# A home of its own for the first expert's down weights, and down loads that wait one expert longer

## The chip, the cores and the metric

The kernel runs on one core of one Trainium2 chip. A core has TensorE (PE, with PEld for its weight loads), VectorE (DVE), ScalarE (ACT), GpSimd (POOL) and SyncE (SP); here SP does no arithmetic and issues most of the loads. The metric is the device time of the program in microseconds; before the change the median of three runs is 556.16 us (553.88 to 557.66).

## The reference

One layer of a decoder trunk for 256 prompt tokens and 64 sample tokens, 320 tokens of width 1024 together, everything in float32. A wide projection, a pooling branch, a differential attention branch, their merge and a LayerNorm come first. The change lies in the mixture of experts that follows, 4 groups of 8 experts, two experts chosen per token:

```python
for g in range(N_EXPERT_GROUPS):
    h = jax.nn.silu(jnp.einsum('nd,edf->nef', xt, w_gate[g])) * jnp.einsum('nd,edf->nef', xt, w_up[g])
    y = y + jnp.einsum('nef,efd->nd', h * comb[:, g, :, None], w_down[g])
x2 = layer_norm(DEEPNORM_ALPHA * x1 + y, ln2_g, ln2_b)
x3 = layer_norm(DEEPNORM_ALPHA * x2 + sigmoid(x2 @ w_ple_gate + b) * (p @ w_ple), ln3_g, ln3_b)
```

Each of the 32 experts has three matrices of 1 MB (gate 1024x256, up 1024x256, down 256x1024), so 96 MB are read in all.

## The kernel before

The kernel is written engine by engine: each engine has a program of its own in a fixed order, and semaphores with explicit counts order the engines against one another. No planner moves anything.

The routing sorts the 640 (token, expert) pairs by expert; every expert then takes a window of 64 sorted rows. In what follows the experts are numbered 1 to 32, in the order in which PE takes them, and `pair(n)` means gate and up weights of expert n, `down(n)` its down weights. (The code counts from 0: `load_pair(0)` is pair(1).) PE's work on expert n:

- `gate_up` (matmuls at L2050): needs pair(n) and the picked rows `xg`; it ends with `main["gu"]` at n.
- `turn_hidden` (L2056), then `down` (L2063): needs down(n) and `hT`; it ends with `main["y"]` at n. `down` of expert n runs after `gate_up` of expert n+1, so PE's order is gate_up(n+1), down(n), gate_up(n+2), down(n+1).
- `turn_result` (L2070) transposes an earlier result, which DVE then weights and puts into `YsT` (L1394).

The weights pass through `ring`, 12 slots of 1 MB in SBUF, three for each expert: expert n uses slots 3*((n-1)%4), +1 (pair) and +2 (down). A slot is loaded again when its user is done. All of these loads are issued by SP, one after the other, in the order of its program, and each wait of SP stands in front of all that SP issues behind it. The output projection's weights lie in slots 2 to 5 until `wo_ps` reaches 6, so the first burst of expert loads starts there: pair(2), down(1), pair(3), down(2), pair(4), down(3), down(4), with pair(1) loaded earlier. Then SP waits for gate_up(1), loads pair(5), and goes through a loop:

```python
with sp.Fori(0, EARLY // 4 - 1) as i:
    for j in range(4):
        sp.wait_ge(main["gu"], i * 4 + (j + 2))
        load_again(3 * ((j + 1) % 4), wg_d, KD, i * 4 + (j + 5))
        load_again(3 * ((j + 1) % 4) + 1, wu_d, KD, i * 4 + (j + 5))
        sp.wait_ge(main["y"], i * 4 + (j + 1))
        load_again(3 * j + 2, wd_d, 2, i * 4 + (j + 4))
```

In numbers from 1: for n = 2, 3, ...: wait gu(n), load pair(n+4), wait y(n-1), load down(n+3). The last loads, from pair(30) on, are written out (L488 to L493), and the four pieces of `w_ple_gate` follow them into the slots (the slots 0 to 3).

PE runs experts 1 to 8 written out (`first_experts`); inside its eighth step, before down(7), it also gathers the second half of the sorted rows (`other_half`, L1992) and turns four results. Experts 9 to 28 run in a loop of four, then PE makes two embedding products (L1956), then experts 29 to 32, written out. DVE computes the weights of the sorted rows in `slot_weights` (L1431 to L1434), between its work for experts 2 and 3, in the buffers `CT` and `weighted` of the arena.

Of the kernel before, what the change touches and what calls it, by code (L numbers as in the profile page):

```python
# [14 lines left out]
P = 128  # L15
D = 1024
# [4 lines left out]
TILES = 3  # L21
# [6 lines left out]
EXPERTS, EG, EE, FF = 32, 4, 8, 256  # L28
# [4 lines left out]
PLE = 256  # L33
# [6 lines left out]
UNIT = 2048  # L40
RING = 12
# [5 lines left out]
U_EXPERT = 24  # L47
EARLY = EXPERTS - 4
# [7 lines left out]
def slot_of(i):  # L56

    if i < U_BRANCH:
        return i % FRONT
    if i < U_EXPERT:  # L60
        return (4, 5, 0, 1, 2, 3, 4, 5)[i - U_BRANCH]
    return i % RING


def turn_of(i):

    return sum(slot_of(m) == slot_of(i) for m in range(i + 1))
# [48 lines left out]
def hybrid_step(nc, a):  # L116

    ctx = ExitStack()
    with ctx:
# [3 lines left out]
        def sem(name):  # L123
            return ctx.enter_context(nc.semaphore(name))
# [3 lines left out]
        ring = fixed("ring", [P, RING, UNIT])  # L128
# [10 lines left out]
        def rounded(name, off, shape):  # L139

            return nc.alloc_sbuf_tensor_at(name, shape, F32R, offset=ARENA + off)
# [5 lines left out]
        def at(off, shape, dt=F32):  # L147

            n = int(np.prod(shape[1:]))
            v = arena[:, off // 4:off // 4 + n]  # L150
            if dt != F32:
                v = v.bitcast(dt)
            if len(shape) == 3:
                v = v.rearrange("p (a b) -> p a b", a=shape[1])
            if len(shape) == 4:
                v = v.rearrange("p (a b c) -> p a b c", a=shape[1], b=shape[2])
            return v
# [35 lines left out]
        w_grp = at(48384, [P, GROUPS, P])  # L193
# [20 lines left out]
        XsT = at(38912, [P, KD, SORTED])  # L214
        PT = rounded("permutation", 61440, [P, TILES, PAIRS])

        x_part = [rounded(f"x_part{n}", off, [P, D]) for n, off in enumerate((0, 4096, 76800, 80896, 16384))]
        CT = at(69120, [P, PAIRS])
        YsT = at(61440, [P, KD, SORTED])
        p_tm = at(85248, [P, TILES, PLE])  # L220
        xg = at(88064, [P, 2, KD * WIN])
        weighted = at(71680, [P, PAIRS])
        iota = at(92160, [P, PAIRS])
# [3 lines left out]
        pT = at(22528, [P, 2, T])  # L227
        sig, gg, hh = (at(25088 + 512 * i, [P, P]) for i in range(3))
        hT = at(8448, [P, P])
        y_s = at(85248, [P, 512])  # L230
        parked = {n: at(off, [P, 512]) for n, off in ((1, 74240), (2, 71680), (3, 20480), (4, 36864), (5, 85248), (6, 20480), (7, 85248))}

        yj_high = rounded("yj_high", 38912, [P, 5, D])
        yj_low = [nc.alloc_sbuf_tensor_at(f"yj_low{n}", [P, D], F32R, offset=off) for n, off in enumerate(
# [58 lines left out]
        iota32 = cst[:, C_IOTA:C_IOTA + 32]  # L293


        w_in_slot = [sem(f"w_in_slot{i}") for i in range(RING)]
        x_here = [sem("x_here0"), sem("x_here1")]
        ident_here, cst_here, vec_here, grp_here = map(sem, ("ident_here", "cst_here", "vec_here", "grp_here"))
        wgrp_here = sem("wgrp_here")
        pages_here, vec_zero, ones_set, qbd_zero = map(sem, ("pages_here", "vec_zero", "ones_set", "qbd_zero"))  # L300
        xt_ps, xh_set, xl_set, wh_set, wl_set = map(sem, ("xt_ps", "xh_set", "xl_set", "wh_set", "wl_set"))
        vec_ps, col_set, lam_ps, lam_exp = map(sem, ("vec_ps", "col_set", "lam_ps", "lam_exp"))
# [13 lines left out]
        x2_here, ln1_here, wo_ps, wo_used = map(sem, ("x2_here", "ln1_here", "wo_ps", "wo_used"))  # L316
# [10 lines left out]
        main = {n: sem("main_" + n) for n in steps}  # L327
# [16 lines left out]
        wd_d = a["w_down"].rearrange("l g e (p k) d -> (l g e) p k d", p=P)  # L344
# [5 lines left out]
        pp_d = a["p_prompt"].rearrange("l b (t p) d -> p (l b t) d", p=P)  # L350
        ps_d = a["p_sample"].rearrange("l s t d -> (l s t) d")

        def unit(slot, k):
            return ring[:, slot, :].rearrange("p (k n) -> p k n", k=k)

        def grouped(v):

# [63 lines left out]
        def _(sp):  # L421
# [12 lines left out]
            def load(i, src, k):  # L434

                before = [m for m in range(i) if slot_of(m) == slot_of(i)]
                if before:
                    wait_used(before[-1])
                elif i >= U_BRANCH:
                    sp.wait_ge(br_ps, KD)  # L440
                sp.dma_start(unit(slot_of(i), k), src).then_inc(w_in_slot[slot_of(i)], 16)
# [24 lines left out]
            def load_pair(e):  # L466
                load(U_EXPERT + 3 * e, wg_d[e], KD)
                load(U_EXPERT + 3 * e + 1, wu_d[e], KD)

            def load_down(e):  # L470
                load(U_EXPERT + 3 * e + 2, wd_d[e], 2)

            def load_again(slot, w, k, expert):
                src = w[bass.ds(expert, 1), :, :, :].rearrange("o p k n -> p (o k) n")
                sp.dma_start(unit(slot, k), src).then_inc(w_in_slot[slot], 16)

            load_pair(0)
            for e in range(1, 4):
                load_pair(e)
                load_down(e - 1)  # L480
            load_down(3)
            load_pair(4)
            with sp.Fori(0, EARLY // 4 - 1) as i:
                for j in range(4):
                    sp.wait_ge(main["gu"], i * 4 + (j + 2))
                    load_again(3 * ((j + 1) % 4), wg_d, KD, i * 4 + (j + 5))
                    load_again(3 * ((j + 1) % 4) + 1, wu_d, KD, i * 4 + (j + 5))
                    sp.wait_ge(main["y"], i * 4 + (j + 1))  # L488
                    load_again(3 * j + 2, wd_d, 2, i * 4 + (j + 4))
            for e in range(EARLY + 1, EXPERTS):  # L490
                load_pair(e)
                load_down(e - 1)
            load_down(EXPERTS - 1)  # L493
            for c in range(4):
                load(U_GATE + c, pg_d[c], KD)

# [42 lines left out]
        def _(pool):  # L539
# [31 lines left out]
            pool.memset(lvP[0][:, :, 0:15], 0.0).then_inc(pre_zero, 1)  # L571
            pool.wait_ge(pre_zero, 1)
            pool.wait_ge(kt_v, SEQS)
            pool.dma_start(w_grp[:], a["w_pool_grp"].rearrange("l g c e -> c (l g) e")).then_inc(wgrp_here, 16)
            pool.wait_ge(spv_ps, SEQS)
            pool.wait_ge(z_out, U_JOBS + 4)
            pool.wait_ge(st_set, 2)
            for n in range(1, 5):
                src, dst, step, g = level(n - 1), level(n), 2 ** (n - 1), n - 1
# [38 lines left out]
            for n in GATE_POOL:  # L618
                c, k = gate_piece(n)
# [364 lines left out]
        def _(dve):  # L984
# [325 lines left out]
                link(V.tensor_reduce(idx[:, :], cand[:], AX.X, ALU.min))  # L1310

            dve.wait_ge(rt_ps, 1)
            dve.wait_ge(grp_here, 32)
            lp = bank[6][:, 0:108].rearrange("p (t n) -> p t n", t=3)
            V.tensor_tensor(logits[:, 0:2, :], lp[:, 0:2, :], br_row[:, :].unsqueeze(1).to_broadcast([P, 2, 36]), ALU.add)
            link(V.tensor_tensor(logits[0:64, 2, :], lp[0:64, 2, :], br_row[0:64, :], ALU.add))
# [61 lines left out]
            off = bank[6][:, 128:160]  # L1378
# [45 lines left out]

            def slot_weights():

                for t in range(TILES):
                    r = ROWS[t]
                    for pos, c in ((pos1, c1), (pos2, c2)):
                        if t == 0 and pos is pos1:  # L1430
                            link(V.tensor_scalar(CT[:, :], iota[:, :], pos[:, 0:1], c[:, 0:1], ALU.is_equal, ALU.mult))  # L1431
                            continue
                        link(V.tensor_scalar(weighted[0:r, :], iota[0:r, :], pos[0:r, t:t + 1], c[0:r, t:t + 1], ALU.is_equal, ALU.mult))
                        last = V.tensor_tensor(CT[0:r, :], CT[0:r, :], weighted[0:r, :], ALU.add)  # L1434
                        if t < 2 or pos is pos1:
                            link(last)
                last.then_inc(ct_set, 1)
                dve.wait_ge(ct_set, 1)
                link(V.memset(slot_weight[:, PAIRS:SORTED], 0.0))
# [177 lines left out]
        def _(pe):  # L1617
# [268 lines left out]
            for h in range(H):  # L1886
                mm(bank[2 + h][:, 0:T], ones[32 * h:32 * h + 1, :], rs[32 * h:32 * h + 1, :], start=True, stop=True).then_inc(ms_ps, 1)
            z_job(29)
            pe.wait_ge(wgrp_here, 16)
            pe.wait_ge(ya_set, 1)  # L1890
            for g in range(GROUPS):
                pe.wait_ge(d_set, g + 1)
# [7 lines left out]
            for n in range(KD):  # L1900
                j = Z_JOBS + n
# [213 lines left out]
            def in_turn(more):  # L2115

                def here(j, r):
                    slot = 3 * j + r if j >= 0 else RING - 1
                    pe.wait_ge(w_in_slot[slot], more + 16 * (turn_of(U_EXPERT + slot) - (j < 0)))
                return here  # L2120

            def late(j, r):
# [106 lines left out]
```

## Time and profile before

| | us |
|---|---|
| median of three runs | 556.16 (553.88 to 557.66) |
| the profiled execution, its own time | 558.13 |
| span of its trace | 556.5 |
| PE busy | 522.5 (94%) |
| DVE busy | 287.5 (52%) |
| ACT busy | 189.7 (34%) |
| loads of the experts' weights, median from issue to landing | 14.2 (gate), 16.3 (up), 17.7 (down) |

All times in the text are counted from the start of the span. The span and 1.6 us outside it make the profiled execution's own time, which is 1.97 us above the median of the runs. A load is not an engine's busy time: its issue stands in the timeline of SP's queue (SPq), and its duration is told as the time from issue to landing.

### The profile page before, as it was taken

The page shows a single profiled execution, that of the slowest core. Times are in us where ns is not written, and L with a number is a line of the kernel's source. Part 1 is how long each engine was busy: PE and PEld are TensorE (multiplying, and loading weights), DVE is VectorE, ACT ScalarE, POOL GpSimd, SP SyncE. Part 2 cuts the span into 40 slices and gives each one's busy share as a digit, 9 for nine tenths or more (in the row PEclk, how much of TensorE's full clock was granted, in tenths as well). Part 3 has the DMA queues.
Part 4 walks back from the last instruction along what each step waited for, and adds up shares of the span by engine and source line. Part 5 has one row for each costly group of instructions (what it writes and reads, how often), then busy time and mean ns, then how long its engine had stood idle before and what let it go on. Part 6 is the DMA issues. An engine that isn't in the chain of part 4 may idle for free.

```text
span 556.5 us, 9662 instructions
## 1 busy us (share of the span) xinstructions
PE 522.5 (94%) x3685; PEld 400.3 (72%) x3685; DVE 287.5 (52%) x615; ACT 189.7 (34%) x366; POOL 64.9 (12%) x91
## 2 busy tenths in 40 slices
PE   7999989999999999999999999999988899979992
PEld 7999878888899998767555666656545546466771
DVE  3543866555475797676831232223222213468877
ACT  4445664444364361172111311111111121354433
POOL 2000012322351530000000000000000000033010
PEclk9999999999999999979999999999999999979997
DMA  8998455755231980097799999999999999990201
GB/s 264 380 349 263 123 167 201 251 205 172 100 129 26 323 296 21 29 423 303 306 424 421 400 403 423 423 422 421 421 422 422 422 420 421 377 317 7 57 39 57
DMA packets 48796, 153.72 MB, mean 276 GB/s; under 512 B 3376, under 2 KB 28149, under 8 KB 36336
## 3 DMA queue, kind: packets, MB, share of 16 engines
q1 hardware_dynamic: 43778, 138.25, 64.6%
q0 software_dynamic: 3936, 12.60, 7.1%
q10 hardware_dynamic: 1046, 2.37, 1.3%
q8 instruction: 24, 0.39, 0.3%
q14 instruction: 12, 0.10, 0.1%
HBM read 150.43 MB, written 2.90 MB: 276 GB/s over the span
## 4 chain that ended last, share of the span: by engine, by line
PE 74%; DMA 11%; DVE 8%; ACT 3%; issue 2%; POOL 2%; SPq 1%; DVEq 0%; ACTq 0%; POOLq 0%
PE bank L1716 19%; PE bank L2050 17%; DMA ring<-in_w_up_dram 9%; PE bank L2063 8%; PE bank L1659 4%; PE bank L1910 3%; PE bank L1992 2%; PE bank L2170 2%; PE bank L1676 2%; PE bank L1956 2%; PE bank L2070 2%; PE bank L1771 1%; DMA vec<-in_lam_k_dram 1%; PE bank L2056 1%; DVE arena L1239 1%
## 5 line engine op out<-in xcount | busy, mean ns | idle before, releaser
L2050 PE MATMUL bank<-ring,arena 128*64 128x256 f32 x1024 | 122.3, 388 | 6.5 <-DMA ring<-in_w_up_dram 6.5
L2050 PEld LDWEIGHTS bank<-ring,arena 128*64 128x64 f32 x1024 | 83.7, 135 | 51.8 <-issue 20.3
L1716 PE MATMUL bank<-x_high,w_high 128*128 128x320 f32 x248 | 79.3, 320 | 0.0
L1716 PE MATMUL bank<-x_low,w_high 128*128 128x320 f32 x248 | 76.7, 309 | 0.0
L1716 PE MATMUL bank<-x_high,w_low 128*128 128x320 f32 x248 | 76.5, 308 | 0.0
L1394 DVE TENSOR_TENSOR arena<-bank,arena 128x512 f32 x32 | 22.1, 692 | 104.9 <-PE bank L2070 101.2
L2063 PE MATMUL bank<-ring,arena 128*64 128x512 f32 x256 | 62.0, 601 | 2.9 <-ACT arena L888 2.7
L1014 DVE TENSOR_TENSOR w_low<-ring,w_high 128x1024 fp32r<-128x1024 f32 x32 | 40.2, 1260 | 32.9 <-ACT w_high L653 32.9
L1716 PEld LDWEIGHTS bank<-x_high,w_high 128*128 128x128 f32 x248 | 46.6, 188 | 2.4 <-issue 2.3
L1716 PEld LDWEIGHTS bank<-x_low,w_high 128*128 128x128 f32 x248 | 46.7, 188 | 0.1
L1716 PEld LDWEIGHTS bank<-x_high,w_low 128*128 128x128 f32 x248 | 46.6, 188 | 0.0
L888 ACT COPY arena<-bank 128x128 f32<-128x128 f32 x32 | 8.5, 267 | 110.4 <-PE bank L2056 110.4
L892 ACT COPY arena<-bank 128x512 f32<-128x512 f32 x32 | 18.8, 586 | 61.3 <-PE bank L2063 56.6
L621 POOL TENSOR_TENSOR gw_low<-ring,gw_high 128x1024 fp32r<-128x1024 f32 x4 | 9.5, 2378 | 247.2 <-ACT gw_high L929 247.2
L2063 PEld LDWEIGHTS bank<-ring,arena 128*64 128x64 f32 x256 | 18.1, 136 | 25.8 <-issue 25.8
L653 ACT CAST w_high<-ring 128x1024 fp32r<-128x1024 f32 x32 | 33.0, 1040 | 1.4 <-DMA ring<-in_w_in_dram 1.4
L1382 DVE COPY arena<-arena 128x512 f32 (+1 forms) x32 | 13.7, 427 | 27.4 <-issue 16.2
L1387 DVE TENSOR_TENSOR arena<-bank,arena 128x128 f32<-128x128 f32 x32 | 9.3, 291 | 22.9 <-ACT arena L883 18.5
L681 ACT ACTIVATE arena<-bank,col 128x320 f32<-128x320 f32 x16 | 8.4, 528 | 33.5 <-PE bank L1716 33.5
L2070 PE MATMUL bank<-cst,arena 128*128 128x128 f32 x128 | 18.6, 273 | 1.2 <-ACT arena L892 1.2
L552 POOL DMA_DIRECT2D arena<-in_cache_k_dram x16 | 8.6, 539 | 81.7 <-issue 81.7
L1659 PE MATMUL bank<-gw_high,x_high 128*128 128x512 f32 x48 | 16.9, 396 | 0.0
(326 smaller groups left out, 893.6 us busy)
## 6 DMA issues: line engine op xcount, KB each, us to landing
ring<-in_w_gate_dram SPq DMA_DIRECT2D x32, 1024.0 KB, 14.2
ring<-in_w_up_dram SPq DMA_DIRECT2D x32, 1024.0 KB, 16.3
ring<-in_w_down_dram SPq DMA_DIRECT2D x32, 1024.0 KB, 17.7
ring<-in_w_in_dram SPq DMA_DIRECT2D x16, 1024.0 KB, 11.3
arena<-in_cache_k_dram POOLq DMA_DIRECT2D x16, 256.0 KB, 3.7
arena<-in_cache_v_dram POOLq DMA_DIRECT2D x16, 256.0 KB, 3.6
ring<-in_w_o_dram SPq DMA_DIRECT2D x4, 1024.0 KB, 10.8
ring<-in_w_ple_gate_dram SPq DMA_DIRECT2D x4, 1024.0 KB, 17.0
```

The costliest lines, as they stand in the source:

```text
L653: nc.scalar.copy(w_high[:, j % 4], unit(slot_of(j // 2), KD)[:, :, P * (j % 2):P * (j % 2 + 1)]).then_inc(wh_set, 1)
L892: nc.scalar.copy(dst[:], bank[3][:, :]).then_inc(q["ys"], 1)
L1014: V.tensor_tensor(w_low[:, j % 4], unit(slot_of(j // 2), KD)[:, :, P * (j % 2):P * (j % 2 + 1)], w_high[:, j % 4].bitcast(F32), ALU.subtra ...
L1382: V.tensor_copy(xg[:, b, :].rearrange("p (k n) -> p k n", k=KD), XsT[:, :, bass.ds(place, WIN)]).then_inc(done, 1)
L1394: V.tensor_tensor(YsT[:, :, bass.ds(place, WIN)].rearrange("p (d c) n -> p c d n", d=2), b[:, :].rearrange("p (c d n) -> p c d n", c=4, d= ...
L1659: last = mm(b[0:x.shape[1], :].rearrange("p (s n) -> p s n", n=256), x, w[:, 2 * hf:2 * hf + 2, k, :], start=(n == 0), stop=(n == len(prod ...
L1676: last = mm(bank[4 + c // 2][:, 256 * (c % 2):256 * (c % 2) + 256], x, w[:, c, k, :], start=(n == 0), stop=(n == len(products) - 1))
L1716: last = mm(bank[j % 2][:, 0:T], w[:, j % 4, k, :], x[:, k, :], start=(k == n == 0), stop=(k == KD - 1 and n == 2))
L1910: last = mm(bank[2 * w + n % 2][:, 0:T], wp[:, j % 4, 4 * w + k, :], yp_[:, k, :], start=(k == m == 0), stop=(k == 3 and m == 2))
L2050: last = mm(b[WIN * f:WIN * (f + 1), 0:256].rearrange("p (s n) -> p s n", s=2), x[:, WIN * k:WIN * (k + 1)], w[:, :, k, f, :], start=(k == ...
L2063: last = mm(bank[3][WIN * d:WIN * (d + 1), :], hT[:, WIN * f:WIN * (f + 1)], unit(slot, 2)[:, f, 512 * d:512 * (d + 1)], start=(f == 0), s ...
L2070: last = nc.tensor.transpose(b[:, P * c:P * (c + 1)], src[:, P * c:P * (c + 1)], ident)
```

## The change

Down weights of expert 1 get a buffer of their own, `first_down` at 69120 of the arena; it is called slot 12 (`RING`) and has a thirteenth semaphore. Slot 2 is thereby free in the first burst, and down(5) is loaded into it there, at the end of the burst. In the loop and after it, the down loads move by one expert: for n = 2, 3, ...: wait gu(n), load pair(n+4), wait y(n), load down(n+4). The last loads become pair(30), down(30), pair(31), pair(32), down(31), down(32). As `first_down` lies over `CT` and `weighted`, DVE's `slot_weights` waits for y(1). Some buffers of the arena move by a few hundred bytes (`x_part`, `p_tm`, `y_s`, `parked`), and the semaphore of `w_grp` is merged with that of the router's biases, `grp_here` (waits for 48 in place of 16 and 32), so the number of semaphores is unchanged.

```diff
-    return i % RING
+    return RING if i == U_EXPERT + 2 else i % RING
...
+        first_down = at(69120, [P, UNIT])
+
         def unit(slot, k):
-            return ring[:, slot, :].rearrange("p (k n) -> p k n", k=k)
+            return (first_down if slot == RING else ring[:, slot, :]).rearrange("p (k n) -> p k n", k=k)
...
                 before = [m for m in range(i) if slot_of(m) == slot_of(i)]
-                if before:
+                if i == U_EXPERT + 2:
+                    sp.wait_ge(wo_ps, 6)
+                elif before:
                     wait_used(before[-1])
...
             load_down(3)
+            load_down(4)
             load_pair(4)
...
-                    sp.wait_ge(main["y"], i * 4 + (j + 1))
-                    load_again(3 * j + 2, wd_d, 2, i * 4 + (j + 4))
-            for e in range(EARLY + 1, EXPERTS):
-                load_pair(e)
-                load_down(e - 1)
-            load_down(EXPERTS - 1)
+                    sp.wait_ge(main["y"], i * 4 + (j + 2))
+                    load_again(3 * ((j + 1) % 4) + 2, wd_d, 2, i * 4 + (j + 5))
+            load_pair(EARLY + 1)
+            load_down(EARLY + 1)
+            load_pair(EARLY + 2)
+            load_pair(EARLY + 3)
+            load_down(EARLY + 2)
+            load_down(EARLY + 3)
...
             def slot_weights():
 
+                dve.wait_ge(main["y"], 1)
```

SP's program from the end of the first burst into the loop, before the change (`in_w_gate`, `in_w_up`, `in_w_down` are the three matrices of an expert; `main_gu` and `main_y` are the semaphores of gate_up and down):

```order
L441 DMA ring<-in_w_down_dram 128x2048 [waits br_ps] x2
L441 DMA ring<-in_w_gate_dram 128x2048 [waits main_gu]
L441 DMA ring<-in_w_up_dram 128x2048 [waits main_gu]
L483 UNCONDITIONAL_BRANCH
L483 ISA
L475 ISA [waits main_gu]
L475 DMA ring<-in_w_gate_dram 128x2048
L475 DMA ring<-in_w_up_dram 128x2048
L488 REGISTER_ALU
L475 ISA [waits main_y]
L475 DMA ring<-in_w_down_dram 128x2048
```

A third down load now ends the burst, in SP's program after the change, and the loop's order of kinds stays as it was while the count that `main_y` waits for is one higher:

```order
L444 DMA ring<-in_w_down_dram 128x2048 [waits br_ps] x2
L444 DMA ring<-in_w_down_dram 128x2048 [waits wo_ps]
L444 DMA ring<-in_w_gate_dram 128x2048 [waits main_gu]
L444 DMA ring<-in_w_up_dram 128x2048 [waits main_gu]
L487 UNCONDITIONAL_BRANCH
L487 ISA
L478 ISA [waits main_gu]
L478 DMA ring<-in_w_gate_dram 128x2048
L478 DMA ring<-in_w_up_dram 128x2048
L478 DMA ring<-in_w_down_dram 128x2048 [waits main_y]
```

The moved down load stands one place later against PE's work, not against SP's own gate and up loads. On DVE, the pick of the rows for expert 4 is followed by `slot_weights`, before the change:

```order
L1382 COPY arena<-arena 128x512
L1431 TENSOR_SCALAR arena<-arena,small 128x640
L1433 TENSOR_SCALAR arena<-arena,small 128x640 [waits chain_v]
L1434 TENSOR_TENSOR arena<-arena 128x640 [waits chain_v]
L1433 TENSOR_SCALAR arena<-arena,small 128x640 [waits chain_v]
```

After the change the same place on DVE reads:

```order
L1388 COPY arena<-arena 128x512
L1438 TENSOR_SCALAR arena<-arena,small 128x640 [waits main_y]
L1440 TENSOR_SCALAR arena<-arena,small 128x640 [waits chain_v]
L1441 TENSOR_TENSOR arena<-arena 128x640 [waits chain_v]
L1440 TENSOR_SCALAR arena<-arena,small 128x640 [waits chain_v]
```

Only the wait of the first instruction is new there; nothing moved.

## Rows read from the trace of the kernel before

**Rows 1.** The page: DMA share in tenths, GB/s, 40 slices of the span.

```profile
DMA  8998455755231980097799999999999999990201
GB/s 264 380 349 263 123 167 201 251 205 172 100 129 26 323 296 21 29 423 303 306 424 421 400 403 423 423 422 421 421 422 422 422 420 421 377 317 7 57 39 57
```

**Rows 2.** Waits of PE, 395 to 450: total us, times, longest.

```profile
PE bank L2050 <- DMA ring<-in_w_up_dram: 6.5, 7, 1.0
```

**Rows 3.** Chain that ended last, experts 11, 12 and 28: start, us, what.

```profile
332.33 3.62 PE bank L2050 x32
...
338.59 3.62 PE bank L2050 x32
...
421.36 25.24 DMA ring<-in_w_up_dram
...
446.74 3.85 PE bank L2050 x32
...
453.22 3.78 PE bank L1956 x12
```

**Rows 4.** Stretches: engines' busy us, then granted clock, DMA share, GB/s.

```profile
260.50:266.50 6.00, 6.00 (x53) 4.14 (x54) 2.94 (x20) 1.95 (x4) 0.00 (x0) 1.00 0.03 8
280.00:318.00 38.00, 35.70 (x253) 23.67 (x251) 7.80 (x21) 9.43 (x25) 0.00 (x0) 1.00 1.01 419
318.00:319.00 1.00, 1.00 (x6) 0.34 (x6) 0.27 (x1) 0.00 (x0) 0.00 (x0) 1.00 0.52 205
330.00:400.00 70.00, 69.87 (x503) 42.74 (x503) 19.19 (x45) 11.79 (x35) 0.00 (x0) 1.00 1.01 422
400.00:446.70 46.70, 40.19 (x276) 22.19 (x272) 11.39 (x28) 6.78 (x19) 0.00 (x0) 1.00 1.01 422
```

**Rows 5.** SP's timeline, start, us: gate(5), down(5), gate(7), down(6).

```profile
265.79 0.33 SPq L441 DMA_DIRECT2D ring<-in_w_gate_dram  x1
...
272.19 0.33 SPq L475 DMA_DIRECT2D ring<-in_w_down_dram  x1
275.82 0.33 SPq L475 DMA_DIRECT2D ring<-in_w_gate_dram  x1
...
278.31 0.33 SPq L475 DMA_DIRECT2D ring<-in_w_down_dram  x1
```

**Rows 6.** SP's timeline: up(11), down(10), pair(12), down(11).

```profile
301.31 0.38 SPq L475 DMA_DIRECT2D ring<-in_w_up_dram  x1
303.38 0.33 SPq L475 DMA_DIRECT2D ring<-in_w_down_dram  x1
316.98 0.33 SPq L475 DMA_DIRECT2D ring<-in_w_gate_dram  x1
317.45 0.33 SPq L475 DMA_DIRECT2D ring<-in_w_up_dram  x1
319.83 0.33 SPq L475 DMA_DIRECT2D ring<-in_w_down_dram  x1
```

**Rows 7.** Landing (last number, us) of loads issued 265.79, 269.57, 301.31, 316.98, 317.45.

```profile
ring<-in_w_gate_dram SPq DMA_DIRECT2D x1, 1024.0 KB, 4.8
...
ring<-in_w_gate_dram SPq DMA_DIRECT2D x1, 1024.0 KB, 7.7
...
ring<-in_w_up_dram SPq DMA_DIRECT2D x1, 1024.0 KB, 16.0
...
ring<-in_w_gate_dram SPq DMA_DIRECT2D x1, 1024.0 KB, 5.3
...
ring<-in_w_up_dram SPq DMA_DIRECT2D x1, 1024.0 KB, 8.2
```

**Rows 8.** DVE's and PE's timeline around y(1): pick, slot_weights; down(1).

```profile
271.70 0.43 DVE L1382 COPY arena<-arena 128x512 f32 x1 [0.46 <-issue]
272.04 0.61 DVE L1431 TENSOR_SCALAR arena<-arena,small 128x640 f32<-128x640 f32 x1
...
270.08 1.94 PE L2063 MATMUL bank<-ring,arena 128*64 128x512 f32 x8 [0.45 <-ACT arena L888]
```

More of the change, by code:

```diff
@@ L215, in hybrid_step @@
         PT = rounded("permutation", 61440, [P, TILES, PAIRS])
-        x_part = [rounded(f"x_part{n}", off, [P, D]) for n, off in enumerate((0, 4096, 76800, 80896, 16384))]
+        x_part = [rounded(f"x_part{n}", off, [P, D]) for n, off in enumerate((0, 4096, 77312, 81408, 16384))]
         CT = at(69120, [P, PAIRS])
         YsT = at(61440, [P, KD, SORTED])
-        p_tm = at(85248, [P, TILES, PLE])
+        p_tm = at(88064, [P, TILES, PLE])
         xg = at(88064, [P, 2, KD * WIN])
@@ L229, in hybrid_step @@
         hT = at(8448, [P, P])
-        y_s = at(85248, [P, 512])
-        parked = {n: at(off, [P, 512]) for n, off in ((1, 74240), (2, 71680), (3, 20480), (4, 36864), (5, 85248), (6, 20480), (7, 85248))}
+        y_s = at(85504, [P, 512])
+        parked = {n: at(off, [P, 512]) for n, off in ((1, 74240), (2, 71680), (3, 20480), (4, 36864), (5, 85504), (6, 20480), (7, 85504))}
         yj_high = rounded("yj_high", 38912, [P, 5, D])
@@ L293, in hybrid_step @@
         iota32 = cst[:, C_IOTA:C_IOTA + 32]
-        w_in_slot = [sem(f"w_in_slot{i}") for i in range(RING)]
+        w_in_slot = [sem(f"w_in_slot{i}") for i in range(RING + 1)]
         x_here = [sem("x_here0"), sem("x_here1")]
         ident_here, cst_here, vec_here, grp_here = map(sem, ("ident_here", "cst_here", "vec_here", "grp_here"))
-        wgrp_here = sem("wgrp_here")
         pages_here, vec_zero, ones_set, qbd_zero = map(sem, ("pages_here", "vec_zero", "ones_set", "qbd_zero"))
@@ L573, in _ @@
             pool.wait_ge(kt_v, SEQS)
-            pool.dma_start(w_grp[:], a["w_pool_grp"].rearrange("l g c e -> c (l g) e")).then_inc(wgrp_here, 16)
+            pool.dma_start(w_grp[:], a["w_pool_grp"].rearrange("l g c e -> c (l g) e")).then_inc(grp_here, 16)
             pool.wait_ge(spv_ps, SEQS)
@@ L1312, in _ @@
             dve.wait_ge(rt_ps, 1)
-            dve.wait_ge(grp_here, 32)
+            dve.wait_ge(grp_here, 48)
             lp = bank[6][:, 0:108].rearrange("p (t n) -> p t n", t=3)
@@ L1888, in _ @@
             z_job(29)
-            pe.wait_ge(wgrp_here, 16)
+            pe.wait_ge(grp_here, 48)
             pe.wait_ge(ya_set, 1)
@@ L2118, in here @@
                     slot = 3 * j + r if j >= 0 else RING - 1
-                    pe.wait_ge(w_in_slot[slot], more + 16 * (turn_of(U_EXPERT + slot) - (j < 0)))
+                    pe.wait_ge(w_in_slot[slot], more + 16 * (turn_of(U_EXPERT + RING + slot) - 1 - (j < 0)))
                 return here
```

## Prediction

> **What bounds the kernel now.** I read the page's slices first. From slice 17 on the DMA engines are full almost without a break, at 420 GB/s and more, and just before lie two nearly empty slices and a gap [rows 1]. So the experts are a race between the stream of weights and PE. The stretches give the stream's pace: 421 to 422 GB/s, which is 2.49 us for a load of 1 MB (1.0486 MB over 0.4215 MB per us) and 7.47 us for the three of an expert [rows 4]. The chain gives PE's pace: gate_up of expert 11 at 332.33 and of expert 12 at 338.59, 6.26 us an expert [rows 3]. PE is faster by 1.2 us an expert, so it eats up its lead; near the end of the loop it waits for up weights, 7 times for 6.5 us in all, and for nothing else from the ring [rows 2]. The last such wait ends with up(28) at 446.6, and gate_up(28) starts at 446.74; behind it PE has two embedding products of 3.78 us [rows 3], and after those it doesn't wait for a weight again. The end of the kernel therefore moves with the landing of up(28), one for one, and the question is when that lands.
>
> **The extra load in the burst.** The stream stands still from 260.5 to 266.5 (share 0.03) [rows 4], since SP has nothing that it may issue until gate_up(1). Down(5) now goes there, 2.49 us of transfer inside a hole of 6 us: it costs nothing, and takes one load out of the stream behind the hole. What does up(28) gain by it? Count what stands ahead of up(n) in SP's order behind the hole. Before: pairs 5 to n, downs 5 to n-2. After: pairs 5 to n, downs 6 to n-1. The loads are as many. Each iteration now brings the down weights of the next expert in the place of those that were taken out, and PE never waits for down weights. So up(28) gains nothing. Only from pair(32) on is a place gained, as the end of the list has down(30) ahead of pair(31) and no down between pairs 31 and 32; there PE doesn't wait. The gain of the burst on the path that sets the end is 0.
>
> **The later wait in the loop.** It is SP's program that stalls, and behind it stand all gate and up loads. Before, SP waited for gu(n), loaded pair(n+4), waited for y(n-1), which follows gu(n) at once in PE's order, and was ready for gu(n+1). After, it waits for y(n), which comes behind gate_up(n+1). So pair(n+5) is issued behind down(n+4) and only at y(n). Where the queue has work for more than that, this costs nothing. There are two places where it hasn't.
>
> First place, y(2). Before, down(5) went out at 272.19, pair(7) at 275.82 and down(6) at 278.31 [rows 5]; after, the first thing behind pair(6) goes out at 278.31. Gate(6) landed 7.7 us after 269.57, at 277.3 [rows 7], and up(6) 2.49 us behind, at 279.8. A load that finds the queue empty lands 4.8 to 5.3 us after its issue (those of 265.79 and 316.98) [rows 7], so down(6) lands at 283.1 to 283.6 in place of 282.3, and the stream is 0.8 to 1.3 us late.
>
> Second place, y(7). Between gate_up(7) and down(7) PE does the gather of the second half, so there is a long hole in the issues: down(10) at 303.38, then pair(12) at 316.98 and down(11) at 319.83 [rows 6]. Up(11), issued at 301.31, landed 16.0 us later at 317.3 [rows 7], and down(10) behind it; the new loads just met the end of the queue (share 0.52 from 318 to 319) [rows 4]. Before, gate(12) landed 5.3 us after 316.98 and up(12) 8.2 us after 317.45, at 325.65 [rows 7]. After, SP sits at y(7), which is the issue of 319.83. Down(10) has gone out ahead of pair(11) and up(11) ends at 318.1 to 318.6 with the delay of the first place; then the queue is empty until 319.83, so that the first delay is absorbed here, and is not added. Then down(11) lands at 319.83 + 4.8 to 5.3 = 324.6 to 325.1, and up(12) two loads of 2.49 us later, at 329.6 to 330.1. Before, up(12) was 0.9 us later than its place behind gate(12) would have it (8.2 us after 317.45 is 3.4 us behind gate(12), not 2.5); if that is met again, it is 330.5 to 331.0. Against 325.65 the stream is late by 4.0 to 5.4 us. I take the middle, 4.7.
>
> The Trainium skill bears on this on its page "DMA: Bandwidth & Descriptors", in "Anatomy of one DMA — SWDGE (gpsimd) path": semaphores are waited for by the issuing sequencer, the DMA engines only consume their queues, and a transfer takes about 2.0 us and its bytes over 436 GB/s. For 1 MB that is 4.4 us alone and 2.4 in the stream, where the rows show 4.8 to 5.3 and 2.49 [rows 4, 7]; an estimate by the page would put up(12) at 329.0, 3.4 us late or 4.3 with the 0.9. The measured rows decide here.
>
> **From there to the end.** The stream is full from 330 to 446.7, at a share of 1.01 [rows 4], so nothing is caught up: each three loads are issued at y(n), every 6.26 us, for a transfer of 7.47. Up(12) has some 13 us of lead on gate_up(12) at 338.59, now 8.2. PE uses up 1.2 us of it an expert and so meets the stream 4 experts sooner, at gate_up(18) or so; the waits for up weights become 11 or so, of about 11.2 us in all in place of 6.5. Up(28) lands at 451.3. Behind it the order of the last loads is no worse: pairs 29 and 30 keep their places, pair(32) gains one, and the embedding products of 3.78 us cover the pace. The tail moves whole.
>
> **Small edits.** DVE's slot_weights now waits for y(1). Down(1) runs from 270.08 for 1.94 us, to 272.02, and the pick ahead of slot_weights is over at 272.1; slot_weights started at 272.04 [rows 8]. The wait is met when DVE comes to it: 0 to 0.1 us. Behind it on DVE stand the products of expert 3, which PE needs after gate_up(4); if the cover went, each us of delay would be a us on PE. The arena's offsets and the merged semaphore change no instruction's size; PE's wait for 48 covers the same load of `w_grp` as before and the two of the biases that are issued ahead of it on the same queue, so 0.
>
> **Sum.** 0 for the burst, 0 for the first place (absorbed), 4.7 for the second, 0 to 0.1 for the wait of DVE: +4.7 us. The profiled execution's span goes from 556.5 to 561.2, its own time from 558.13 to 562.8; as it was 1.97 above the median, the median goes from 556.16 to 560.9. This is 0.8% slower, just inside the 1% that a measurement of this kernel tells from no change.
>
> **The rivals.**
> *The second stall is worse.* A restart needn't take 5.3 us: gate(6), issued at 269.57 into a queue that had nearly run out, took 7.7 [rows 7]. If down(11) takes that, everything is 2.4 to 2.9 us later: +7.2, 563.4. For it speaks that row, the first with an address from a register after a pause; against it that 316.98 is such a load too, and after a real pause.
> *The stalls are hidden, no change.* If y(7) came early enough or the queue held work for longer, up(12) would be where it was: 556.2. Against it speaks that the queue ran dry at 318 even with pair(12) issued at 316.98. It would also be so if the lost places were made up behind 400, against the share of 1.01.
> *The freed place counts, faster.* The 2.49 us that were moved into the hole are taken from the whole stream, up(28) lands that much sooner, and PE waits 4.0 us instead of 6.5: 553.7. It decides for faster if the queue never runs out after the hole, so that only the number of bytes behind it matters, and if PE's wait at the end is for the last byte and not for up(28). For it speaks that the stream is the bound; against it the count above, since up(28) has as many loads ahead as before, and the wait is for up weights alone [rows 2].
>
> **How the numbers follow.** Forecast 0.69, worse stall 0.17, no change 0.10, faster 0.04. The predicted time is 560.9. The forecast's own band is 4.0 to 5.4 with 1.9 us of scatter of the median either way: 558 to 563. Leaving out the faster case, most of no change and a half of the worse stall, the range is 557.0 to 563.2. Slower by over 1% means over 561.7: most of the worse stall (0.14) and a quarter of the forecast (0.18), 0.32 in all. Faster by over 1% is under 550.6, which no case reaches by itself: 0.02. Within 1%: 0.66.
>
> **What would show it.** In the profile of the changed kernel: the hole before gate_up(1) shorter by 2.5 us; a pause of the DMA engines near 278 to 280 and a longer one, of 3 us or so, at 318 to 321.5; up(12) landing near 330; PE's waits for up weights from gate_up(18) on, 11 of them, 11 us in all; gate_up(28) starting at 451.4. The sum is wrong if up(12) lands by 327 or after 332, if slot_weights starts later than 272.3, or if the time between gate_up(28) and the end is not what it was.

## The result, and the profile after

The change makes the kernel slower by 0.7%: the median is 559.93 us (558.82 to 561.35, seven runs) against 556.44 beside it (553.88 to 558.83, with one disturbed run left out), a ratio of 1.0072 (95%: 1.0052 to 1.0091), or +4.0 us (2.9 to 5.1); the two medians as they stand are 3.5 apart. The profiled execution after the change took 560.57, with a span of 558.9.

The two spans differ by 2.4 us alone, since gate_up(1) started at 261.90 before and at 260.37 after. In the traces of all kernels here it starts anywhere from 259.79 to 262.00, those with the front of the kernel before as well as those with that of the changed one, so I don't count this to the change. In the trace before, a stretch ahead of it ran at a granted clock of 0.50 (busy us of PE, PEld, DVE, ACT, POOL, then granted clock, DMA share, GB/s):

```profile
240.00:245.00 5.00, 5.00 (x24) 3.66 (x24) 3.97 (x12) 4.80 (x7) 0.00 (x0) 0.50 1.02 429
```

From here on I count each trace from its own start of gate_up(1), and call that "on the common clock". Then gate_up(28) starts at 184.84 before and at 188.86 after, +4.0, and from there to the end of the span it is 109.8 and 109.7. All of the loss lies between gate_up(1) and gate_up(28).

PE's waits from 260 to 495 of the changed kernel (total us, times, longest), which answer to [rows 2]:

```profile
PE bank L2057 <- DMA ring<-in_w_up_dram: 9.6, 10, 1.0
```

PE's timeline after: the first wait for an up load, the last one, and the embedding products (start, us, group, in brackets the idle time ahead of it and its releaser):

```profile
382.09 3.84 PE L2057 MATMUL bank<-ring,arena 128*64 128x256 f32 x32 [0.97 <-DMA ring<-in_w_up_dram]
...
449.23 3.85 PE L2057 MATMUL bank<-ring,arena 128*64 128x256 f32 x32 [0.92 <-DMA ring<-in_w_up_dram]
...
455.65 3.85 PE L1963 MATMUL bank<-cst,arena 128*128 128x512 f32 x12
```

Ten waits stand in the place of seven, 9.6 us in the place of 6.5, and the last still ends with up(28). Where the delay comes from is seen in SP's timeline after (against [rows 5, 6]): down(6), gate(7); up(11); down(11), gate(12), up(12).

```profile
276.78 0.33 SPq L478 DMA_DIRECT2D ring<-in_w_down_dram  x1
277.39 0.33 SPq L478 DMA_DIRECT2D ring<-in_w_gate_dram  x1
...
302.86 0.38 SPq L478 DMA_DIRECT2D ring<-in_w_up_dram  x1
...
318.31 0.33 SPq L478 DMA_DIRECT2D ring<-in_w_down_dram  x1
318.89 0.33 SPq L478 DMA_DIRECT2D ring<-in_w_gate_dram  x1
319.37 0.33 SPq L478 DMA_DIRECT2D ring<-in_w_up_dram  x1
```

The landings of up(11) and of the last three (last number, us from the issue), against [rows 7]:

```profile
ring<-in_w_up_dram SPq DMA_DIRECT2D x1, 1024.0 KB, 14.9
ring<-in_w_down_dram SPq DMA_DIRECT2D x1, 1024.0 KB, 4.9
ring<-in_w_gate_dram SPq DMA_DIRECT2D x1, 1024.0 KB, 6.7
ring<-in_w_up_dram SPq DMA_DIRECT2D x1, 1024.0 KB, 9.1
```

And the stretches after, against [rows 4]: the hole at gate_up(1), the two pauses, and the stream behind them.

```profile
263.20:265.20 2.00, 2.00 (x22) 1.26 (x20) 1.20 (x6) 0.28 (x1) 0.00 (x0) 1.00 0.04 16
276.00:277.50 1.50, 1.50 (x14) 0.90 (x12) 1.43 (x3) 0.00 (x0) 0.00 (x0) 1.00 0.01 5
315.50:319.00 3.50, 3.50 (x25) 1.84 (x25) 1.38 (x2) 1.03 (x3) 0.00 (x0) 1.00 0.09 33
330.00:446.00 116.00, 107.16 (x760) 62.80 (x757) 28.05 (x67) 17.13 (x50) 0.00 (x0) 1.00 1.01 422
```

Down(5) lies in the hole as planned: some 2 us are left of its 6, of which down(5) took 2.5 and the earlier gate_up(1) 1.5. The queue runs dry at 276, until y(2) lets down(6) go, and again from 315.5, until y(7) lets down(11) go at 318.31. Pair(12) stands behind down(11); on the common clock it is issued at 58.52 in place of 55.08, and up(12) lands at 319.37 + 9.1 = 328.47, which is 68.1 in place of 63.75: +4.4. From there the stream is as full as before, and gate_up(28) is 4.0 late.

### The profile page after: what moved, and what is told of

The parts are those of the page before. It is cut to its first block, busy times and chain, and to the rows that moved or that the text cites. A ratio compares the mean times of both kernels' runs of the same rounds, so it can differ in the third digit from the quotient of the medians.

```text
span 558.9 us, 9661 instructions
## 1 busy us (share of the span) xinstructions
PE 521.3 (93%) x3685; PEld 397.6 (71%) x3685; DVE 287.3 (51%) x615; ACT 190.0 (34%) x366; POOL 64.9 (12%) x91
## 4 chain that ended last, share of the span: by engine, by line
PE 69%; DMA 14%; DVE 10%; ACT 3%; issue 2%; POOL 2%; SPq 1%; DVEq 0%; ACTq 0%; POOLq 0%
PE bank L1723 19%; PE bank L2057 15%; DMA ring<-in_w_up_dram 11%; PE bank L2070 8%; PE bank L1666 4%; PE bank L1917 3%; PE bank L1999 2%; PE bank L2177 2%; PE bank L1683 2%; DMA ring<-in_w_in_dram 2%; PE bank L2077 2%; PE bank L1778 1%; PE bank L2063 1%; DVE arena L1245 1%; PE bank L1792 1%
## 5 line engine op out<-in xcount | busy, mean ns | idle before, releaser
L2070 PE MATMUL bank<-ring,arena 128*64 128x512 f32 x248 | 60.0, 601 | 2.5 <-ACT arena L894 2.2
## 6 DMA issues: line engine op xcount, KB each, us to landing
ring<-in_w_in_dram SPq DMA_DIRECT2D x16, 1024.0 KB, 11.2
```

The lines of the kernel that those rows point to most:

```text
L2070: last = mm(bank[3][WIN * d:WIN * (d + 1), :], hT[:, WIN * f:WIN * (f + 1)], unit(slot, 2)[:, f, 512 * d:512 * (d + 1)], start=(f == 0), s ...
```

## The experiments

My theory at this point: only the stall at y(7) counts, and the place that is freed in the burst gains nothing since up(28) has as many loads ahead of it as before. The first four runs undo one part each; the later ones follow where they missed. "Up(12)" and "gate_up(28)" below are its landing and its start on the common clock, from one trace of each kernel (before: 63.75 and 184.84; after: 68.1 and 188.86).

**Pairs first.** The freed place is kept; from pair(7) on, SP's order of kinds and its waits are again those of before.

```diff
+            load_pair(5)
...
-                    sp.wait_ge(main["gu"], i * 4 + (j + 2))
-                    load_again(3 * ((j + 1) % 4), wg_d, KD, i * 4 + (j + 5))
+                    sp.wait_ge(main["gu"], i * 4 + (j + 3))
+                    load_again(3 * ((j + 2) % 4), wg_d, KD, i * 4 + (j + 6))
...
                     sp.wait_ge(main["y"], i * 4 + (j + 2))
```

> The changed kernel with SP's order turned round in the loop: pair(n+5) is issued at gu(n+1), ahead of the wait for y(n) and of down(n+4); the home of the first down weights and the load of down(5) in the burst stay. Theory (SP's wait for y(n) holds back the gate and up loads behind it, and the freed place pays only if it is not given away again): no pause at y(2) or y(7), one load less ahead of each up load than in the kernel before, so up(28) lands about 2.5 us sooner than before the change, PE's waits for up weights fall from 6.5 to about 4 us, time about 553.9, ratio to before 0.9955 (0.994 to 0.998). Rival one (the home, the arena's new offsets or DVE's wait cost the time, not the order): the ratio stays near 1.007. Rival two (a place in the stream is worth nothing, only pauses count): 1.000.

Measured: 0.9990 (0.9966 to 1.0014). The whole loss is gone: PE waits 6.1 us, 7 times, and gate_up(28) starts at 184.40. But the gain that a shorter stream should have brought isn't there. SP's timeline of this kernel, the down load ahead of the hole and the pair behind it:

```profile
301.92 0.33 SPq L478 DMA_DIRECT2D ring<-in_w_down_dram  x1
315.38 0.33 SPq L478 DMA_DIRECT2D ring<-in_w_gate_dram  x1
315.80 0.38 SPq L478 DMA_DIRECT2D ring<-in_w_up_dram  x1
```

Pair(12) goes out at 315.38, at 55.11 on the common clock, where before had it at 55.08. It can't go sooner, as its slots are those of expert 8, and gate_up(8) starts behind PE's gather of the second half. One load less ahead of it leaves the queue dry the sooner (DMA share 0.57 from 312 to 319 of this trace, 0.94 in the same stretch of the common clock before). On the common clock down(10) lands at 55.20 in place of 57.87, 2.7 sooner, but gate(12), behind it, at 59.93 in place of 60.33, and up(12) at 63.84 in place of 63.75. What was gained before the hole is lost in the hole.

**No burst.** Down(5) goes behind pair(5), so the freed place is not filled in the burst; the rest is as after.

```diff
-            load_down(4)
             load_pair(4)
+            load_down(4)
```

> The changed kernel with down(5) taken out of the burst and issued behind pair(5), after gate_up(1); the loop as changed. Theory: the pause at y(7) is set by the issue of down(11), whatever ran before it, so up(12) lands where it does in the changed kernel and the time is the same, ratio to before 1.007 (1.005 to 1.009). Rival (what counts is the number of bytes behind the hole): 2.5 us more than the changed kernel, 1.0115.

Measured: 1.0084 (1.0059 to 1.0108), gate_up(28) at 188.72. The burst by itself is worth nothing that can be measured.

**Pair ahead of down at y(7) alone.** The changed loop, but its first steps written out, with pair(12) ahead of down(11).

```diff
...
+            load_pair(10)
+            load_pair(11)
+            load_down(10)
+            load_down(11)
...
```

> The changed kernel with one place of SP's order turned: pair(12) at gu(8) ahead of y(7) and down(11); all other places as changed (the first eight steps written out with fixed addresses). Theory: this one place makes the time, so nearly all of the 4 us come back, ratio 1.000 (0.998 to 1.002), PE's waits for up weights back to 6 to 7 us. Rival (every iteration's later issue costs a part): most of the loss stays, 1.005 or more.

Measured: 1.0048 (1.0032 to 1.0065). A miss. Up(12) is back at 63.44, but up(13) is at 73.93, where before has 71.25, and gate_up(28) starts at 187.47. With the one turn only, down(11) and down(12) both stand ahead of pair(13): the delay of y(7) is undone, and, counted from the hole, one load more than before stands ahead of all later pairs.

**Pair ahead of down at y(2) alone.** The same for pair(7) and down(6): it takes the first pause away.

```diff
+            load_pair(5)
+            load_pair(6)
+            load_down(5)
+            load_down(6)
...
```

> The changed kernel with the other place turned alone: pair(7) at gu(3) ahead of y(2) and down(6); all else as changed (the first eight steps with fixed addresses). Theory: the pause near 278 goes, the one at y(7) stays and absorbs it, so up(12) lands as in the changed kernel: ratio 1.007 (1.005 to 1.009). Rival (the two pauses add): 0.8 to 1.3 us less than the changed kernel, 1.005.

Measured: 1.0056 (1.0034 to 1.0078). The pause is gone (DMA share 0.98 from 276 to 277, after: 0.02), and up(7) lands at 21.89 in place of 27.62. Up(12) lands at 67.91 (after: 68.1) and gate_up(28) starts at 189.01 (after: 188.86). The first pause costs nothing, as the second one swallows it. That rests on the traces: the interval of the ratio holds both the change's 1.0072 and the rival's 1.005.

**Two places turned.** Pairs 12 and 13 ahead of downs 11 and 12.

```diff
...
+            load_pair(10)
+            load_pair(11)
+            load_down(10)
+            load_pair(12)
+            load_down(11)
+            load_down(12)
...
```

> As the swap at 7, and pair(13) too goes out at gu(9), ahead of y(8) and down(12); the other places as changed. Theory, mended after the swap at 7 gave back only a part (its up(12) landed in time, but up(13) did not): behind the long hole the queue is empty at more than one step, and each wait for y(n) there is hidden behind the one before. With 7 and 8 turned, up(13) lands 71.3 us after gate_up(1) starts, as before the change, and the whole loss is back: ratio 1.000 (0.998 to 1.002), up(28) at 184.7. Rival (the later issue costs a part in every iteration): still 1.003 or more.

Measured: 1.0056 (1.0037 to 1.0075), a miss. Up(12) and up(13) land at 63.69 and 71.57, near before's 63.75 and 71.25; up(16), behind the place where the order falls back to down ahead of pair, is at 98.82 in place of 95.14, and gate_up(28) at 188.60. To turn the order at some places only moves the cost to the next.

**The hole made shorter.** The remaining question was why the freed place didn't pay. Of each of the 8 pieces of the second-half gather, 4 of the 5 products are left out (so the second half's rows are not the reference's), in before and in pairs-first.

```diff
-                    gather_all(j)
+                    mm(gather_bank(j)[:, 0:320], x_part[0][:, P * (j % KD):P * (j % KD + 1)], PT[:, 0, 320:640], start=True, stop=True).then_inc(ga_ps, 1)
```

In before:

> The kernel before with the second half's gather cut to one of its five products for each of its eight pieces (so experts from the eighth on get only a part of their rows); PE reaches gate_up(8) some 2.5 us sooner. Theory (in the kernel before, up(12) lands in its place in a nearly full stream, not held by gu(8)): the stream hardly moves, up(28) 0 to 0.9 us sooner, ratio 0.9995 (0.998 to 1.000), PE's waits for up weights grow by what PE gained. Rival (PE's hole is itself on the path): 2.5 us less, 0.9955.

Measured: 0.9967 (0.9945 to 0.9989). PE's timeline: the gather, the turned results and gate_up(8):

```profile
301.26 2.33 PE L2027 MATMUL bank<-permutation,x_part 128*128 128x320 f32 x8
...
305.68 1.91 PE L2070 MATMUL bank<-cst,arena 128*128 128x128 f32 x16
307.52 3.85 PE L2050 MATMUL bank<-ring,arena 128*64 128x256 f32 x32
```

Gate_up(8) starts at 307.52, at 47.64 on the common clock in place of 51.04 (3.4 sooner), and gate_up(28) at 181.94 in place of 184.84 (2.9 sooner). That is nearer to the rival than to the theory, but not one for one. Behind the hole the stream has no pause now (share 0.95 and more in every stretch looked at from 299 to 317), and up(12) lands 1.5 sooner, at 62.24. The other 1.4 come between up(13) and up(16), where before's trace took 23.9 us and this one 22.6 for the same nine loads. The ratio is worth 1.8 us (0.6 to 3.1); its interval holds the rival's 0.9955 and just reaches the theory's range. So the hole holds back the experts' stream already in the kernel before, by 1.5 to 2.9 us of the 3.4.

In pairs-first:

> The kernel with pairs first and the freed place, with the same cut of the gather. Theory (there the place gained was lost again in the hole, as pair(12) cannot be issued before gate_up(8) has freed its slots): with the hole 2.5 us shorter up(12) lands some 2.5 us sooner than with the full gather, at 61.3 us after the start of gate_up(1), and up(28) at 181.8; ratio to before 0.9955 (0.994 to 0.997), and 1.6 to 2.6 us below the kernel before with the same cut. Rival (a place in the stream is worth nothing): the same time as the kernel before with the cut.

Measured: 0.9977 (0.9954 to 0.9999), a miss: no better than the cut in before (554.47 against 554.55), where 1.6 to 2.6 us less was forecast. In the trace gate_up(8) is 1.8 sooner than in pairs-first (49.27 against 51.08), and not 3.4, as PE ran at a granted clock of 0.50 for 2.6 us ahead of it:

```profile
304.40:307.00 2.60, 2.59 (x6) 1.70 (x7) 0.43 (x1) 0.48 (x2) 0.00 (x0) 0.50 0.99 410
```

So pair(12) goes out at 53.29 and not at 51.67, as in before with the short gather, and the DMA engines run short of work once more (share 0.58 from 312.5 to 315). Gate_up(28) is 1.8 sooner as well (182.58 against 184.40). In this trace the place is again lost in the hole. Why the median of all runs shows nothing of it either is not settled.

**Pair(12) held back in before.** The kernel before, with pair(12) waiting for y(7) as it does after the change, but still ahead of down(11): the later issue alone.

```diff
...
+            load_down(9)
+            sp.wait_ge(main["y"], 7)
+            load_pair(11)
+            load_down(10)
...
```

> The kernel before with one wait more: SP waits for y(7) ahead of pair(12), nothing else moves (the first eight steps with fixed addresses). Theory: gate(12) is then issued 2.85 us later into an empty queue and lands 4.8 to 5.3 us after, up(12) 1.6 to 2.4 us later than before, and all behind it: ratio 1.0036 (1.002 to 1.005). Rival (a single late issue is caught up): 1.000.

Measured: 1.0031 (1.0015 to 1.0046). SP's timeline: down(10), then pair(12) and down(11):

```profile
301.56 0.33 SPq L441 DMA_DIRECT2D ring<-in_w_down_dram  x1
318.02 0.33 SPq L441 DMA_DIRECT2D ring<-in_w_gate_dram  x1
318.39 0.59 SPq L441 DMA_DIRECT2D ring<-in_w_up_dram  x1
319.04 0.42 SPq L441 DMA_DIRECT2D ring<-in_w_down_dram  x1
```

Pair(12) is issued 2.88 us later on the common clock (57.96 against 55.08). Up(12) lands 1.4 late, a little less than the 1.6 to 2.4 forecast, up(13) 2.07 late, and gate_up(28) starts 1.15 late. By the ratio the later issue costs 1.7 us (0.8 to 2.6).

**Down first, but only late.** Pairs-first up to pair(17), then the changed loop: the stall at y(7) is gone, and what is left of the change is that from pair(18) on each pair has one more down load ahead of it.

```diff
...
+            load_pair(16)
+            load_down(15)
+            load_down(16)
+            with sp.Fori(0, EARLY // 4 - 4) as i:
...
```

> Pairs first as far as pair(17), where the queue has long been full again, and from pair(18) on the changed order (down(17) and every later down load one place ahead). No pause of the stream is in reach of this switch. Theory, mended: the changed loss of 4.0 us has two parts, the issue at y(7) in place of gu(8), and one more load of 2.49 us ahead of every later pair, for which the place gained in the burst no longer pays, since the hole at expert 8 has emptied the queue in between. The switch alone then costs 2.49 us: up(28) lands 186.7 us after the start of gate_up(1) in place of 184.25 with pairs first throughout, ratio to before 1.0035 (1.002 to 1.005). Rival (the order costs only where the queue runs dry): as with pairs first, 184.3, ratio 0.999.

Measured: 1.0044 (1.0022 to 1.0067). Up(12) lands at 63.74, as before. PE's waits and its last one:

```profile
PE bank L2081 <- DMA ring<-in_w_up_dram: 7.7, 8, 1.0
```

```profile
446.70 3.85 PE L2081 MATMUL bank<-ring,arena 128*64 128x256 f32 x32 [0.97 <-DMA ring<-in_w_up_dram]
```

Gate_up(28) starts at 186.31: 1.9 later than in pairs-first (184.40), with no stall at all. By the two ratios (1.0044 against 0.9990) it is 3.0 us, 1.8 either way. The order alone costs about a load's 2.49 us.

**Turned results behind gate_up(8).** An attempt to let gate_up(8) start sooner with the whole computation kept: the four `turn_result` at the end of the hole move behind gate_up(8).

```diff
+                    if e == FIRST:
+                        for n in range(1, 5):
+                            if n == 3:
+                                pe.wait_ge(weight_set, 2)
+                            turn_result(main, n, bank[4 + (n - 1) % 4], parked[n])
...
                         spread_weights()
-                        for n in range(1, 5):
-                            if n == 3:
-                                pe.wait_ge(weight_set, 2)
-                            turn_result(main, n, bank[4 + (n - 1) % 4], parked[n])
```

On pairs-first:

> Pairs first and the freed place, and PE's four early transposes of results (some 1.7 us) moved from ahead of gate_up(8) to behind it. Theory (behind the hole the stream is timed by gu(8), which frees the slots of pair(12)): gu(8) 1.7 us sooner, up(12) at 62.1 in place of 63.84 and up(28) at 182.5; PE may wait about 1 us for DVE at expert 8's hidden values, which it has to spare there; ratio to before 0.996 (0.994 to 0.998). Rival (DVE's puts, now later, hold PE and with it gu(10), and the gain is lost): 0.999 or more.

Measured: 1.0024 (1.0004 to 1.0044). PE's timeline behind gate_up(8):

```profile
309.72 3.85 PE L2057 MATMUL bank<-ring,arena 128*64 128x256 f32 x32
...
316.25 0.66 PE L2077 MATMUL bank<-cst,arena 128*128 128x128 f32 x4 [0.67 <-DVE arena L1400]
317.76 0.66 PE L2077 MATMUL bank<-cst,arena 128*128 128x128 f32 x4 [0.85 <-DVE arena L1400]
...
320.11 3.79 PE L2057 MATMUL bank<-ring,arena 128*64 128x256 f32 x32
```

Gate_up(8) starts at 49.29 (1.8 sooner than in pairs-first) and up(12) lands at 62.0, but PE now waits for DVE's puts of the turned results, so gate_up(9) starts at 59.68 in place of 57.76, and pair(13), which waits for it, goes out later too. Gate_up(28) is at 184.91. The rival had it. On before:

> The kernel before with the same four transposes moved behind gate_up(8). Theory: gu(8) 1.7 us sooner, but the loads ahead of pair(12) end at 57.9 us after the start of gate_up(1), so up(12) gains 0.9 to 1.7 us, up(28) lands at 183.0 to 183.8; ratio 0.998 (0.9965 to 0.9995), slower than the same edit with pairs first by 0 to 1 us. Rival (as there): 1.000.

Measured: 1.0003 (0.9984 to 1.0021), gate_up(28) at 185.44: no gain either, and again the rival's number. Up(12) lands at 62.25, 1.5 sooner, but gate_up(9) starts at 59.68 here too.

All medians, with gate_up(28) on the common clock. Each ratio is to runs of the kernel before made together with that version's, whose medians were 555.73 to 556.44:

| | median, us | ratio (95%) | gate_up(28) |
|---|---|---|---|
| before | 556.44 | 1 | 184.84 |
| the change | 559.93 | 1.0072 (1.0052, 1.0091) | 188.86 |
| pairs first | 555.81 | 0.9990 (0.9966, 1.0014) | 184.40 |
| no burst | 560.48 | 1.0084 (1.0059, 1.0108) | 188.72 |
| turned at y(7) | 558.56 | 1.0048 (1.0032, 1.0065) | 187.47 |
| turned at y(2) | 559.18 | 1.0056 (1.0034, 1.0078) | 189.01 |
| two turned | 558.78 | 1.0056 (1.0037, 1.0075) | 188.60 |
| before, short gather | 554.55 | 0.9967 (0.9945, 0.9989) | 181.94 |
| pairs first, short gather | 554.47 | 0.9977 (0.9954, 0.9999) | 182.58 |
| before, pair(12) held | 557.56 | 1.0031 (1.0015, 1.0046) | 185.99 |
| down first, late | 558.56 | 1.0044 (1.0022, 1.0067) | 186.31 |
| pairs first, turns late | 556.90 | 1.0024 (1.0004, 1.0044) | 184.91 |
| before, turns late | 556.34 | 1.0003 (0.9984, 1.0021) | 185.44 |

No version that keeps the whole computation beat the kernel before by a measurable amount.

## Why the prediction was right, and where its steps missed

**The bound.** Right: the last wait for a weight is that for up(28), and the time from gate_up(28) to the end stayed (109.8 and 109.7 us). In all traces it lies between 108.6 and 109.9.

**The burst, 0.** Right in its size (no burst: 1.0084 against 1.0072), and in the rival that it beat, "the freed place counts". The count of loads ahead of up(28) is true for the changed order, but it is not the whole reason: in pairs-first up(28) does have one load less ahead, and the time is that of before. The reason that the runs show is the hole at expert 8. Pair(12) needs gate_up(8) done, the queue is dry by then, and a lead from ahead of it is lost. The short gather shows the hole's part from the other side: with gate_up(8) 3.4 us sooner, up(12) is 1.5 and gate_up(28) 2.9 sooner. What is not explained is pairs-first with the short gather, where some of the place should have paid and the median shows nothing.

**The first place, absorbed.** Right; the turn at y(2) removed the pause and left gate_up(28) where it was. Its own size was off: I had the stream late by 0.8 to 1.3 us, and up(11) lands at 57.4 in place of 55.4 on the common clock, 2.0 late. The pause itself was sized well, as gate(7) lands 0.8 late (23.66 against 22.83); the rest came with up(7), which landed 4.0 behind gate(7) where a load in the stream takes 2.49. Most of the DMA engines were done with it sooner (the share falls to 0.16 at 315.5, 55.1 on the common clock, while up(11) lands at 317.76).

**The second place, +4.7.** The place and its mechanism were right: down(11) at y(7) with pair(12) behind it. Up(12) is 4.4 late, within the 4.0 to 5.4 and under the middle that I took; the restart took 4.9 us and the two loads behind it 5.3, where the upper end had the irregularity of before met again in full. One row was misread for that upper end: the gate(12) that took 5.3 ([rows 7]) was not issued into an empty queue, as down(10), issued at 303.38, landed 16.4 later at 319.8. The loads that did find it empty behind gate_up(1) took 4.7 to 4.9. The rival of a worse restart, 7.7 us, did not come. Of the 4.4, 4.0 arrive at gate_up(28). Two runs take it apart. The later issue of pair(12) alone (2.88 us) delays gate_up(28) by 1.15, against before; the order alone, one more down load ahead of each pair, delays it by 1.9, against pairs-first. Together that is 3.1, where the change is 4.0 late against before and 4.5 against pairs-first. By the ratios the two parts are 1.7 and 3.0 us, together 4.7, which leaves nothing over but has wide intervals. One trace of each can't settle the rest: from up(12) to up(28) the same 48 loads took from 119.3 to 121.0 us in different traces. The sum counted the place of down(11) once, as part of a stall, and did not see that the order is a cost of its own, which stays without any stall and comes back wherever the order falls back (the turns at y(7), and at y(7) and y(8)).

**The waits.** Ten of 9.6 us where 11 of 11.2 were forecast, first at gate_up(19) and not at gate_up(18): the smaller delay of 4.0. Gate_up(28) starts at 449.23, where 451.4 was forecast; 1.53 of the difference is gate_up(1)'s own start, the rest the term above.

**DVE's wait, 0 to 0.1.** Right. DVE's and PE's timelines after, around y(1), against [rows 8]: the pick, slot_weights, and down(1):

```profile
270.16 0.43 DVE L1388 COPY arena<-arena 128x512 f32 x1 [0.45 <-issue]
270.52 0.61 DVE L1438 TENSOR_SCALAR arena<-arena,small 128x640 f32<-128x640 f32 x1
```

```profile
268.55 1.94 PE L2070 MATMUL bank<-arena 128*64 128x512 f32 x8 [0.45 <-ACT arena L894]
```

Down(1) ends at 270.49, and slot_weights starts at 270.52, as closely behind its pick as before.

**The estimate by the Trainium skill.** By the Trainium skill's page "DMA: Bandwidth & Descriptors", section "Anatomy of one DMA — SWDGE (gpsimd) path", whose fit is for loads that GpSimd issues while SP issues these, the estimate was an up(12) that is 3.4 us late, or 4.3 with the irregularity added; the trace has 4.4. The 4.4 us that the fit gives for a load by itself stands beside 4.9 for down(11) here. The same section of the Trainium skill says that the issuing sequencer waits for a semaphore, and not the DMA engines; the trace agrees: gate_up(8) was done with pair(12)'s slots at 315.3, and its loads stood behind SP's wait until 318.89.

## What to carry to other kernels

In a queue that issues in order, rank the loads by who waits for them: a load that nobody waits for, put ahead of one that is waited for, costs about its transfer time where the consumer is bound by the stream, even if no stall is seen (here, for one load of 2.49 us, 1.9 in the trace and 3.0 by the ratios). Before giving a prefetch one more buffer, find the last place where the queue runs dry ahead of the bound stretch: depth gained ahead of it is lost there (0.9990 with the buffer and the old order of kinds). What moved the end here was a shorter hole (0.9967 with the short gather, which leaves out a part of the work). Compare two traces from a common event, as their stretches ahead of the change may differ by more than the change does.

## What the runs showed of the hardware

A load of 1 MB issued into an empty queue landed 4.7 to 4.9 us after its issue (gate(12) with pair(12) held 4.7, gate(5) before 4.8, down(11) after 4.9), and in the full stream each took 2.49 us. A load can land well after most of the DMA engines have run out of work: up(11) after landed at 317.76, more than 2 us after the mean share had fallen from 1.04 (314.5 to 315.5) to 0.16:

```profile
314.50:315.50 1.00, 1.00 (x11) 0.51 (x8) 0.69 (x1) 0.00 (x0) 0.00 (x0) 1.00 1.04 434
315.50:316.50 1.00, 1.00 (x11) 0.83 (x11) 0.46 (x1) 0.45 (x2) 0.00 (x0) 1.00 0.16 66
316.50:317.50 1.00, 1.00 (x6) 0.31 (x6) 0.23 (x1) 0.00 (x0) 0.00 (x0) 1.00 0.08 33
```

The granted clock of PE fell to 0.50, the lower of its two levels (1.2 GHz), for some microseconds in places that differ from one execution to another: 240 to 245 in the trace before, 304.4 to 307 in that of pairs-first with the short gather. There the four products and the turned results ahead of gate_up(8) took 2.50 and 2.43 us, where before with the short gather, at a clock of 1.00, has 1.34 and 1.91, and gate_up(8) came 1.6 us later on the common clock.
